# The samples' query chain and twelve gate tiles are taken into the loop over head pairs

## What was changed

The query chain (norm of the latent, up-projection, norms by head, rotary turn, the samples' absorbed queries) and all eight tiles of branch A's gate and four of branch B's (`Z_TILES`) run inside the pair loop, some in each iteration, in columns of PSUM that the loop leaves free. The panels get a new order (`ORDER`), and a part of the cache gathers starts later. The loop's own barrier is gone: engines wait for what they read, and the semaphores are cleared later. The second set of inverses is still computed behind the loop; the order on TensorE in which inverses are merged is changed to stand behind the samples' values. `rope_sums` and `nope_sums` are 14 matmuls that spread each head's sum of squares; `turned_queries` is the rotary turn, `sample_queries` the absorbed queries of the samples (20 small matmuls). The head norms are computed with Ln and Exp on ScalarE, from sums that are already spread to the heads' rows.

```diff
+ORDER = [*range(N_QA[0] - 1)]
+for _pair, _others in enumerate(((*N_QA, N_R(0)), (N_ZA, N_ZA + 1), (N_UQ, N_UQ + 1, N_R(1)), (N_ZA + 2, N_UQ + 2), (N_ZA + 3, N_R(2)), (N_ZB,),
+                                 (N_ZB + 1, N_R(3)), (N_UKT, N_ZB2, N_ZB2 + 1, N_UK))):
+    ORDER += [N_KV(_pair), *_others]
...
+Z_TILES = {1: (N_ZA, 0, 4), 3: (N_ZA, 4, 2), 4: (N_ZA, 6, 2), 5: (N_ZB, 0, 2), 6: (N_ZB, 2, 2)}
...
+
+        for g in range(2):
+            pool.wait_ge(gram_mm, len(JOBS) * (g + 1))
+            pool.wait_ge(gram_act, done(ACT_STEPS, g, "W"))
+            pool.wait_ge(gram_dve, done(DVE_STEPS, g, "W"))
+            if g == 0:
+                nc.clear_and_free_semaphores(M.front_sems)
+                pool.sem_inc(M.cleared, 1)
+                gather(M.kpeg.rearrange("p k d -> p (k d)"), rows("cache_kpe", 32), 2, M.kpe_in)
+                gather(M.kinvg.rearrange("p k d -> p (k d)"), rows("cache_kinv", 32), 2, M.kinv_in)
+                cache_quarter(0)
+            else:
...
+        def z_tile(n, t):
+
+            first, at = (N_ZA, n) if n < KT else (N_ZB, n - KT) if n < KT + 4 else (N_ZB2 - 2, n - KT)
+            w = k_tiles(panel(pe, M, first + at // 2), 256)
+            for k in range(KT):
+                last = by_columns(mm, t, w[:, k, (at % 2) * P:(at % 2 + 1) * P], hT[:, k, W0:T], k == 0, k == KT - 1)
+            if n % 2 == 1:
+                last.then_inc(M.panel_used, 1)
+            return last
+
+        def query_panel(m, first):
+
+            w = panel(pe, M, N_UQ + m)[:, 0:3 * 512].rearrange("p (k n) -> p k n", n=512)
+            for i in range(4):
+                for k in range(3):
+                    last = by_columns(mm, extra_tile(M, first + i), w[:, k, i * P:(i + 1) * P], qan[:, k, :], k == 0, k == 2)
+            last.then_inc(M.panel_used, 1)
...
+        def slot(i):
+
+            pe.wait_ge(v_sb, 2 * i + 2)
+            pe.wait_ge(kk_max, i + 1)
+            if i == 2:
+                pe.wait_ge(q_ok, 1)
+                query_panel(0, 0)
+                query_panel(1, 4)
+            if i in Z_TILES:
+                first, at, n = Z_TILES[i]
+                for t in range(n):
+                    last = z_tile((0 if first == N_ZA else KT) + at + t, extra_tile(M, t))
+            if i == 1:
+                pe.wait_ge(qsq_ok, 1)
+                for k in range(3):
+                    last = mm(extra_tile(M, 8), M.c("ones"), qsq[:, k, :], start=(k == 0), stop=(k == 2))
+            elif i == 3:
+                query_panel(2, 3)
+            elif i == 4:
+                last = rope_sums()
+            elif i == 5:
+                last = nope_sums()
+            elif i == 6:
+                pe.wait_ge(q_ok, 2)
+                last = turned_queries()
+            elif i == NP - 1:
+                pe.wait_ge(q_ok, 4)
+                last = sample_queries()
+            if i + 1 < NP:
+                last = lora(i + 1)
             last.then_inc(lora_mm, 1)

...
             grams(g, "S", "V")
-            if i + 1 < NP:
-                lora(i + 1)
-            if i == NP:
-                pe.wait_ge(v_sb, 2 * NP)
-                wide_tiles(pe, nc, M, N_ZA, hT[:, :, W0:T], bank[1:3], range(2))
+            if more:
+                slot(i)
+            else:
+                pe.wait_ge(slot_ok, NP - 1)
+                for n in range(4, 6):
+                    z_tile(KT + n, bank[0][:, (n - 4) * NW:(n - 3) * NW])
             grams(g, "A")
-            if more:
+            if i % 2 == 0 and more:
                 receptance(i)
             grams(g, "W")
-        wide_tiles(pe, nc, M, N_ZA, hT[:, :, W0:T], bank[1:3], range(2, KT))
+        for n in range(6, 8):
+            z_tile(KT + n, bank[0][:, (n - 4) * NW:(n - 3) * NW])

     @block.scalar
...
+        def slot(i):
+
+            act.wait_ge(lora_mm, i + 2)
+            if i == 1:
+                a.activation(rqa, extra_tile(M, 8), ACT.Ln, bias=M.eps[:, 0:1], scale=1.0 / QL)
+                act.drain()
+                last = a.activation(rqa, rqa, ACT.Exp, scale=-0.5)
+            elif i in (4, 5):
+                act.wait_ge(q_ok, i - 3)
+                for (part, n), at in zip(extra_tiles(M, 3, 6), (0, 3)):
+                    a.activation(rqb[:, at:at + n, :], part, ACT.Ln, bias=M.eps[:, 0:1], scale=1.0 / QK)
+                act.drain()
+                last = a.activation(rqb[:, :, :], rqb[:, :, :], ACT.Exp, scale=-0.5)
+            if i + 1 < NP:
+                decay_gate(i + 1)
+            if i in Z_TILES:
+                first, at, n = Z_TILES[i]
...
+                    rows = slice(32 * w_, 32 * w_ + 32)
+                    last = a.copy(qps[rows, w_, :].rearrange("p (u h t) -> p h u t", u=4, h=4), bank[0][rows, X_AT:X_AT + P].rearrange("p (h u t) -> p h u t", u=4, h=4))
+            if i > 0:
+                last.then_inc(slot_ok, 1)

         def gram(g, job):
...
+        def extras(i):
+
+            dve.wait_ge(slot_ok, i)
+            if i in Z_TILES:
+                first, at, n = Z_TILES[i]
+                part = (za if first == N_ZA else zb)[:, at:at + n, :]
+                tt(part, part, zt[:, 0:n, :], ALU.mult).then_inc(zmul, 1)
+            if i == 1:
+                for k in range(3):
+                    last = stt(qan[:, k, :], M.qa[:, k, :], col("gqa", k), rqa, ALU.mult, ALU.mult)
+            elif i == 4:
+                stt(qr[:, :, :], qr[:, :, :], SCALE, rqb[:, 0:4, :], ALU.mult, ALU.mult)
+                last = stt(qn[:, 6:8, :], qn[:, 6:8, :], SCALE, rqb[:, 4:6, :], ALU.mult, ALU.mult)
+            elif i == 5:
+                for e in range(2):
+                    last = stt(qn[:, e:6:2, :], qn[:, e:6:2, :], SCALE, rqb[:, 3 * e:3 * e + 3, :], ALU.mult, ALU.mult)
+            elif i == 6:
...
+                dr()
+                tt(qr[:, :, :], qr[:, :, :], rqb[:, 0:4, :], ALU.add)
+                for h, rows in enumerate(halves):
+                    last = v.tensor_copy(BDqs[rows, :, h * TD:(h + 1) * TD], qn[rows, :, S0:NW])
+            if i in (1, 4, 5, 6):
+                last.then_inc(q_ok, 1)
...
-        pool.wait_ge(M.act1, 1)
-        pool.wait_ge(M.dve1, 1)
-        pool.wait_ge(M.sp1, 1)
-        pool.wait_ge(gram_mm, len(JOBS) * NP)
-        nc.clear_and_free_semaphores(M.passing)
-        pool.sem_inc(M.cleared, 1)
+        pool.wait_ge(slot_ok, NP - 1)
+        M.cache_quarter(3)


...
 def switch(e, M):

-    e.wait_ge(M.cleared, 1)
     e.wait_ge(M.act1, 1)
...
         pool.drain()
         identities(q, nt)
         identities(q, NTs).then_inc(step, 1)
+        pool.wait_ge(a_in, 32)
+        done = forward_substitution(pool, q, ATs, NTs, tmp, slice(0, H), step, 1)
+        switch(pool, M)
         q.memset(M.Ns[:, :, :], 0.0)
         for c in range(2):
             pool.drain()
...
         pool.wait_ge(M.os_ok, 1)
+        pool.wait_ge(M.sp1, 1)
+        nc.clear_and_free_semaphores(M.passing)
...
         pe.wait_ge(tr_dve, 8)
-
-        pe.wait_ge(M.n_in, N_IN)
-        for b in range(2):
+        ga_tiles = lambda numbers: wide_tiles(pe, nc, M, N_GA, win, bank[1:3], numbers)
+        ga_tiles(range(4))
+        pe.wait_ge(mx_ok, 1)
+        nc.tensor.transpose(bank[5][:, 0:P], mx[:, :], M.c("ident")).then_inc(mxt_mm, 1)
+        ga_tiles((4, 5))
+        pe.wait_ge(dg_ok, 1)
+        mm(bank[6][:, 0:P], M.c("ones"), dg[:, :], start=True, stop=True).then_inc(mxb_mm, 1)
+        ga_tiles((6, 7))
+        for b in range(33):
+            if b % 8 == 0:
+                pe.wait_ge(exp_ok, b // 8 + 1)
+            rows = slice(0, P if b < 32 else TD)
+            mm(bank[7][:, 0:KL], sc[rows, b, :], M.kvg[:, b, :] if b < 32 else cnew[0:TD, :], start=(b == 0), stop=(b == 32))
+        pe.wait_ge(ps_ok, 1)
+        mm(bank[5][:, 0:96], psum[:, :], M.c("ones")[:, 0:96], start=True, stop=True).then_inc(pv_mm, 1)
...
+        def below_diagonal(b):
+
+            pe.wait_ge(M.n_in, N_IN)
...
-        nc.tensor.transpose(bank[5][:, 0:P], mx[:, :], M.c("ident")).then_inc(mxt_mm, 1)
-        pe.wait_ge(dg_ok, 1)
-        mm(bank[6][:, 0:P], M.c("ones"), dg[:, :], start=True, stop=True).then_inc(mxb_mm, 1)
...
+        below_diagonal(0)
         pe.wait_ge(ol_ok, 1)
...
         last.then_inc(olt_mm, 1)
+        below_diagonal(1)
         pe.wait_ge(olt_ok, 1)
...
+        lower_left(0)
...
             values(n)
+            if n == 1:
+                lower_left(1)
         w = k_tiles(panel(pe, M, N_UK2), D, 2)
```

More of the change, by code:

```diff
@@ L307 @@
 OWN_W, SAMPLE_W, NW_REC = 9, 10, 11
-R_AT = 384
+R_AT = 366
+X_AT = 264
 def by_heads(mm, out, w, rhs):
@@ new lines, in query_panel, with rope_sums @@
+        def query_panel(m, first):
[4 more added lines that the diff above has]
+            last.then_inc(M.panel_used, 1)
+        def rope_sums():
+            for first, n, part in ((3, 0, 3), (6, 3, 1)):
+                out = bank[first // 3][:, X_AT:X_AT + part * NW]
```

(121 more changed lines are left out.)

367 lines of the change are left out of this document (186 added, 181 removed).

## The computation

```python
def _mla_query_latent(qa, kva, pos, g_qa, w_uq, g_kva, g_q):
    q = jnp.einsum('btr,rhd->bthd', _rms(qa) * g_qa, w_uq)
    q = _rms(q) * g_q
    q = jnp.concatenate([q[..., :QK_NOPE], _rope(q[..., QK_NOPE:], pos)], -1)
...
# samples: scores of 8 new tokens against 4096 cached latents and the own ones
    q_lat = jnp.einsum('bthd,rhd->bthr', q[..., :QK_NOPE] * g_k[:QK_NOPE], w_uk)
        s = (jnp.einsum('thr,kr->htk', ql, c_all) + jnp.einsum('thr,kr->htk', qp, kp_all)).astype(jnp.float32)
        o_lat = jnp.einsum('htk,kr->thr', p, c_all)
...
# the recurrence, here in chunks of 64 tokens, whose systems (I - A) are inverted
        S = S * d_t[:, :, None, :] - Sk[..., None] * (kk_t * a_t)[:, :, None, :] + v_t[..., None] * k_t[:, :, None, :]
...
    o_a = attention * jax.nn.silu(z_a)
    o_b = recurrence * jax.nn.silu(z_b)
    m = jax.nn.sigmoid(g_a) * (o_a @ w_pa) + jax.nn.sigmoid(g_b) * (o_b @ w_pb)
    y = x + gate * (m @ w_out)
```

## Baseline

| | us |
|---|---|
| median of 3 runs | 647.25 (641.76 to 679.33) |
| the profiled execution | 644.09 |
| its span on the slowest core | 642.6 |
| TensorE busy | 533.8 (83%) |
| VectorE busy | 260.8 (41%) |
| ScalarE busy | 234.6 (37%) |
| GpSimd busy | 136.1 (21%) |
| share of the chain of waits: TensorE, DMA, issue | 64%, 10%, 9% |

### One profiled run, no edit

The page is one execution under the profiler, slowest core; times in us unless marked ns, Lnnn a source line. Parts: engine busy times, 40 slices in busy tenths (PEclk is TensorE's granted clock), DMA queues, the critical chain, the costliest instruction groups (busy, mean ns, idle before and its releaser), DMA issues.

```text
span 642.6 us, 17172 instructions; the slowest of 8 cores (631.9 to 642.6 us)
## 1 busy us (share of the span) xinstructions
PE 533.8 (83%) x6770; PEld 434.6 (68%) x6770; DVE 260.8 (41%) x616; ACT 234.6 (37%) x521; POOL 136.1 (21%) x238
## 2 busy tenths in 40 slices
PE   0899998959999989998368799788899898866776
PEld 0558886848788777777256699777644466765766
DVE  0242233552565676855113433543012275134442
ACT  1422363563765764654130221370028334200000
POOL 0000003000000188810147876000000000144400
PEclk9958998989999997999788789778899999999969
DMA  8799218566627627356896426135012795549532
GB/s 220 253 303 274 70 66 219 198 202 161 153 47 197 179 44 195 81 164 148 195 317 238 137 85 141 52 127 220 0 54 63 243 369 176 200 134 322 222 90 99
DMA packets 76895, 106.98 MB, mean 166 GB/s; under 512 B 61528, under 2 KB 62192, under 8 KB 67984
## 3 DMA queue, kind: packets, MB, share of 16 engines
q1 hardware_dynamic: 69296, 91.29, 46.2%
q0 software_dynamic: 2688, 10.58, 5.6%
q10 hardware_dynamic: 4832, 4.01, 2.5%
HBM read 90.25 MB, written 15.10 MB: 164 GB/s over the span
## 4 chain that ended last, share of the span: by engine, by line
PE 64%; DMA 10%; issue 9%; DVE 6%; ACT 5%; SPq 3%; DVEq 2%; ACTq 1%; POOL 0%; POOLq 0%
PE bank L487 16%; PE bank L131 10%; DMA ring<-in_panels 7%; PE bank L499 3%; PE bank L1386 3%; PE bank L1425 3%; PE bank L1337 2%; PE bank L1409 2%; DMA cst<-in_cst 2%; PE bank L178 1%; PE bank L1947 1%; PE bank L1320 1%; PE bank L1338 1%; PE bank L560 1%; PE bank L1299 1%
## 5 line engine op out<-in xcount | busy, mean ns | idle before, releaser
L487 PE MATMUL bank<-hT,ring 128*128 128x260 f32 x576 | 134.4, 393 | 10.8 <-DMA ring<-in_panels 6.9
L487 PEld LDWEIGHTS bank<-hT,ring 128*128 128x128 f32 x576 | 111.0, 195 | 30.4 <-issue 12.6
L131 PE MATMUL bank<-hT,ring 128*64 128x72 f32 (+1 forms) x1376 | 57.3, 247 | 17.3 <-DMA ring<-in_panels 9.7
L131 PEld LDWEIGHTS bank<-hT,ring 128*64 128x64 f32 x1376 | 53.2, 154 | 22.3 <-issue 21.2
L1069 POOL TENSOR_TENSOR prelude<-prelude,solver_tmp 128x31 f32<-128x31 f32 (+15 forms) x62 | 39.3, 634 | 8.9
L1067 POOL TENSOR_TENSOR solver_tmp<-prelude 128x31 f32<-128x31 f32 (+15 forms) x62 | 34.3, 553 | 8.9
L783 ACT COPY pa_kd<-bank 128x256 f32<-128x256 f32 x32 | 12.4, 389 | 32.8 <-DVE pa_AT L968 29.6
L1024 POOL DMA_DIRECT2D prelude<-rec_a x1 | 0.6, 596 | 111.7 <-DMA rec_as<-pa_AT 111.7
L178 PE MATMUL bank<-prelude,cst 128*128 128x260 f32 x32 | 9.6, 451 | 16.2 <-ACT prelude L217 16.2
L595 PE MATMUL bank<-pa_zD,pa_kb 64*128 64x128 f32 x256 | 19.5, 293 | 4.2 <-DVE pa_kb L932 3.2
L595 PEld LDWEIGHTS bank<-pa_zD,pa_kb 64*128 64x128 f32 x256 | 16.6, 196 | 7.6 <-issue 6.8
(11 more groups left out here) (390 smaller groups left out, 1118.3 us busy)
## 6 DMA issues: line engine op xcount, KB each, us to landing
ring<-in_panels SPq DMA_DIRECT2D x61, 1024.0 KB, 8.2
rec_w<-pa_wT SPq DMA_DIRECT2D x7, 352.0 KB, 5.3
rec_z<-pa_zD SPq DMA_DIRECT2D x8, 288.0 KB, 5.1
hT<-in_x ACTq DMA_DIRECT2D x2, 1040.0 KB, 10.4
cache<-rec_b SPq DMA_DIRECT2D x4, 512.0 KB, 5.1
work<-rec_ak SPq DMA_DIRECT2D x4, 512.0 KB, 6.6
cache<-rec_w SPq DMA_DIRECT2D x4, 512.0 KB, 8.3
work<-rec_z SPq DMA_DIRECT2D x4, 512.0 KB, 6.1
```

Of the source, the lines that this page charges most:

```text
L131: last = mm(out[h], w[:, h], rhs, start=start, stop=stop)
L487: last = mm(out, w[:, k, :], hT[:, k, cols], start=(k == 0), stop=(k == KT - 1))
```

## On the chip

Run time went down by 2.5%.

The kernel takes 629.07 us (median of 5 runs, 628.01 to 651.16) against 641.76 us before (median of 5): the ratio is 0.9748, 95% interval 0.9698 to 0.9798. Timed again on another chip it was 631.15 against 644.93 us, ratio 0.979 (0.9756 to 0.9824).

What follows compares the result with a forecast made beforehand. TensorE bounds the pair loop and is starved behind it; the loop grows some 30 us, inverses come near 427, prompt values near 433 instead of 457.4, so about 24 us of 647 go: 623 us, range 606 to 641.

Steps and rivals of the forecast that it cites:

- The loop ends some 30 us later, the scores start 31 us earlier.: Pair loop: added tiles and query chain end it near 330 us; scores over the cached keys begin near 342 us.
- The 5 us set down for new waits: Inside the pair loop: new waits on ScalarE and on panels add perhaps 5 us to its length.
- The inverses come near 427 us; TensorE waits 25 to 30 us.: Behind the loop: second set's 87 us chain starts about 342; TensorE, done near 396, waits for it before the merge.
- After it some 9 us of products remain: Behind TensorE's wait for the inverses: some 9 us of products, so prompt values start near 433 us.
- Prompt values start at 457.4 us before.: Start of the prompt values in the kernel before, against which the forecast set its start near 433 us.
- The base: Whole kernel before the change: 647 us, from which the forecast took its gain of about 24 us.
- The barrier saves about 3 us.: Loop's end: without the barrier, the chain of the second set of inverses saves about 3 us.
- The way to the slower side: Pair loop: added panels and ScalarE steps stall eight iterations 5 us more each; about 660 us; slower by over 2% 0.08.

## Afterwards

### Why the prediction was nearly right

The forecast was 623 us (606 to 641), faster; the kernel took 629.07 us. The gain, forecast as 24 us, was 16 us between the two profiled executions (644.09 and 628.01) and 13 between the medians.

- **The main cause of the outcome.** Before, 68 us lay between the loop's end and the samples' scores; on the slowest core TensorE stood 14.5 us of them waiting for weight panels and 8.4 us for the query chain's short steps on VectorE. With the query chain and twelve gate tiles in the loop 15 us lie there, and the scores start 27.7 us earlier, although the loop ends 25.5 us later. The later place of the merge of the inverses keeps this lead alive: put back ahead of the samples' gate tiles and values, it makes the kernel slower than before (ratio 1.0226), with a wait of 48.0 us for the inverses. What limits the gain is the second set of inverses, which GpSimd begins when the loop ends, so that TensorE takes it up 18.2 us later than before: it stands waiting for it 13.1 us on the slowest core (13.7 in the mean). With GpSimd's forward substitution cut to 8 of its 31 steps that wait goes, and the kernel takes 615.65 and 620.28 us instead of 628.01 to 629.07.
- **Which part of the change brings the gain.** With the twelve gate tiles right behind the loop the ratio was 0.9807 (0.9697 to 0.9916) against 0.9748 (0.9698 to 0.9798): no difference can be told. The loop ended 14.9 us earlier, the scores began 8.7 us later since six panels had to be loaded, and the merge began at the same time (416.6 us). The missing barrier brings 2 to 3 us. The new order of the merge needs the early scores: in the kernel before TensorE waited for the inverses only 0.7 us in the mean, so there it had next to nothing to gain. That leaves the query chain inside the loop together with the order of the merge. This is by elimination: no run took the query chain back out of the loop, and none gave the kernel before the new order alone. How much the tiles would bring if GpSimd did not wait for the other engines ahead of its substitution stays open.
- **"The loop ends some 30 us later, the scores start 31 us earlier."** Right in kind. Gate tiles cost their full 1.04 us each inside, the samples' queries 6.4 us, the three query panels 4.7 us; the loop grew by 25.5 us. The 5 us set down for new waits were not needed: new waits on ScalarE (2 to 2.4 us each) stand against one of 6.9 us for a panel that is gone. The lead at the scores was 27.7 us, since 15 us of tail (last products, gate tiles, cached keys, the wait for ScalarE) lie between loop and scores, not 12.
- **"The inverses come near 427 us; TensorE waits 25 to 30 us."** Right mechanism, size too large. On the slowest core, whose times the forecast used, the merge starts at 420.8 us and TensorE stands 13.1 us ahead of it. The chain from the load to the merge about kept its length (85.0 us in the mean, 86.6 before). It began earlier than forecast, at 338.6 us and not 342, since the loop grew less and the load no longer waits for the barrier (with the barrier put back it is issued 6.8 us later in the mean). And TensorE was later: it ends the samples' values at 407.7 us and not 396. With 8.08 us of idle work put into the wait it shrank to 6.61 us, and the mean span rose by 1.7 us against one profile of the unedited kernel and by 4.2 us against the other.
- **"After it some 9 us of products remain": the step that missed.** From the merge's start to the prompt values it is 18.2 us, and TensorE has no idle time in it. I estimate that about 7 us of that are the clock, granted at 0.50 (1.2 GHz) for these 18 us: three groups of 128 records take 3.62 us each where they take 2.21 at full clock, and the samples' projection takes 7.01 us where one core of the run with the substitution cut short took 4.18. The other 11 us are the work, some 2 more than the sum had, about one group of 128 records. The Trainium skill ("TensorE: Matmul & The Clock Gate", Part 1: The HAM clock gate) describes an idle array falling to 1.2 GHz; by that rule, the trace agrees, with the 0.50 behind 13.11 us of idle time. But the wait is not the whole of it. With the substitution cut short TensorE goes into the merge without waiting, the first 128 records take 2.21 us, and then the clock falls to 0.50 all the same, within the small matmuls themselves: the projection again takes up to 7.01 us, and from merge to prompt values it is 15.5 us. So 2.7 us of the low clock went with the wait.
- **"Prompt values start at 457.4 us before."** A row was misread. These are TensorE's rows of the kernel before:

```profile
457.35 4.79 PE L1397 MATMUL bank<-work,ring 128*128 128x16 f32 x32 [0.72 <-ACT work L1578]
461.98 16.26 PE L1425 MATMUL bank<-ring,c_lat 128*128 128x512 f32 x32
```

L1397 is the samples' projection, and the prompt values (L1425) start at 462.0 us on that core. The sum has a slip too: a load at 315.5 us, 30 of growth less 3 for the barrier and 87 of chain give 429 us and not 427, and 9 more give 438 for the prompt values and not 433. Misreading and slip cancel, since 462 less 438 is again the forecast's 24 us. And the two wrong sizes above nearly cancel: the inverses came 6 us earlier than forecast and the products behind them took 9 us longer, so the prompt values start at 439.1 us on the slowest core, near the 438. That the lead at the prompt values came close (22.9 us on the slowest cores, 20.3 in the mean) is therefore luck in part. Another 2.5 us go where the last group of the merge (2.21 us) now stands between them, and from the keys on the lead is constant (17.3 to 17.8 us).
- **The base.** The forecast took its 24 us from 647.25 us, a median of 3 runs; over five runs the kernel before has 641.76. The gain fell short by 8 to 11 us, and the time missed by only 6, since the base was 5.5 us too high. That is luck as well.
- **"The barrier saves about 3 us."** About right: with it put back, the scores start 5.9 us later but the merge only 2.7 us, and the mean span grows by 2.1 us.
- **The way to the slower side**, 5 us of new stalls in each of eight pairs, did not occur: the longest new wait in the loop is 2.4 us.

### What to carry to other kernels

When work moves from a starved stretch into a full loop, look for what else starts at the loop's end: every microsecond by which the loop grows delays such a side chain (here GpSimd's inverses, 85 us from load to merge), and that chain, not the stretch that was emptied, can then set the gain. Order the consumer of the side chain as late as its other work allows; here that order decided between 2.5% faster and 2.3% slower. Price small matmuls that follow an idle stretch of TensorE at half clock; here a run of them took the clock down even with no wait ahead.

### What the runs showed of the hardware

- TensorE came out of an idle stretch of 13.11 us at a granted clock of 0.50 and kept it for the 18 us of small matmuls that followed, though it was 100% busy; 128 records of 32x32 took 3.62 us instead of 2.21 us.
- With no wait for the inverses ahead (substitution cut to 8 steps, slowest core) the same small matmuls began at a granted clock of 1.00, and it fell within them: 0.62 from 416 to 420 us and 0.50 from 420 to 424.
- Doing 8.08 us of full-size matmuls at the start of that stretch, with 6.61 us still idle behind them, did not change this: the merge took the same 3.62 us, and the clock from 421 to 439 us was again 0.50. With the gate tiles behind the loop only 3.5 to 4.8 us were idle on seven cores, and there too the first 128 records took 3.62 us.
- GpSimd waited 4.0 to 10.4 us for one small transfer (16 partitions) while the DMA engines were 72 to 95% busy, and 2.6 to 3.6 us for the same transfer while they were 42 to 50% busy, over the eight cores of each kernel.
